# Projecting Hyena's streams in three fp32r products of parts, with the transposes ahead of the last gate panel

**Trace summary.** The page is one execution under the profiler, slowest core; times in us unless marked ns, Lnnn a source line. Parts: engine busy times, 40 slices in busy tenths (PEclk is TensorE's granted clock), DMA queues, the critical chain, the costliest instruction groups (busy, mean ns, idle before and its releaser), DMA issues.

```text
span 1979.3 us, 30300 instructions
## 1 busy us (share of the span) xinstructions
PE 1767.2 (89%) x13286; PEld 1313.4 (66%) x13286; DVE 825.8 (42%) x1300; ACT 638.8 (32%) x964; POOL 107.2 (5%) x102
## 2 busy tenths in 40 slices
PE   7999999999999999999998879968778888969595
PEld 6989899999988899997586543423334554424141
DVE  4689566554698556553624430100103542101011
ACT  5686445445685345541301220000001341000001
POOL 6100000006000000000001000000000000000000
PEclk9999999999999999999998989979889898989797
DMA  6444455555343445646142089999999139999996
GB/s 222 128 150 139 143 158 184 201 184 196 127 150 112 166 158 171 203 141 184 64 184 82 0 343 425 426 424 425 425 422 390 57 143 382 425 425 425 425 425 280
DMA packets 149739, 480.77 MB, mean 243 GB/s; under 512 B 6369, under 2 KB 117288, under 8 KB 125993
## 3 DMA queue, kind: packets, MB, share of 16 engines
q1 hardware_dynamic: 148329, 476.28, 63.2%
q0 software_dynamic: 864, 1.45, 0.4%
q10 hardware_dynamic: 416, 1.11, 0.2%
HBM read 477.77 MB, written 1.05 MB: 242 GB/s over the span
## 4 chain that ended last, share of the span: by engine, by line
PE 71%; DVE 11%; DMA 10%; SPq 3%; ACT 3%; issue 2%; POOL 0%; DVEq 0%; ACTq 0%
PE psum L1460 14%; PE psum L545 11%; PE psum L546 11%; PE psum L547 11%; DMA more_ring<-in_exp_w_down 9%; PE psum L1033 4%; PE psum L1485 3%; PE psum L1244 3%; SPq L164 3%; PE psum L1048 2%; DVE ring_lo L2243 2%; PE psum L1431 2%; PE psum L1509 2%; PE psum L1159 1%; PE psum L1129 1%
## 5 line engine op out<-in xcount | busy, mean ns | idle before, releaser
L2243 DVE TENSOR_TENSOR ring_lo<-ring,w_hi 128x1024 fp32r<-128x1024 f32 (+1 forms) x236 | 276.9, 1187 | 217.3 <-ACT w_hi L1625 216.9
L1625 ACT ACTIVATE w_hi<-ring 128x1024 fp32r<-128x1024 f32 (+3 forms) x268 | 263.3, 1001 | 287.2 <-PE psum L547 243.8
L1460 PE MATMUL psum<-more_ring,xT 128*32 128x256 f32 x2016 | 235.1, 510 | 1.1 <-DMA more_ring<-in_exp_w_up 1.1
L545 PE MATMUL psum<-xT_hi,w_hi 128*128 128x256 f32 x736 | 213.6, 290 | 9.1 <-DVE xT_lo L2285 7.3
L546 PE MATMUL psum<-xT_lo,w_hi 128*128 128x256 f32 x736 | 210.0, 285 | 0.0
L547 PE MATMUL psum<-xT_hi,ring_lo 128*128 128x256 f32 x736 | 209.9, 285 | 0.0
L1460 PEld LDWEIGHTS psum<-more_ring,xT 128*32 128x32 f32 x2016 | 99.2, 117 | 123.9 <-issue 107.2
L1485 PE MATMUL psum<-more_ring,low 128*32 128x512 f32 x624 | 111.6, 739 | 57.2 <-DMA more_ring<-in_exp_w_down 55.9
L545 PEld LDWEIGHTS psum<-xT_hi,w_hi 128*128 128x128 f32 x736 | 142.8, 194 | 15.5 <-issue 7.2
L545 PE MATMUL psum<-x_hi,w_hi 128*128 128x256 f32 x512 | 144.2, 282 | 0.0
L545 PE MATMUL psum<-hid_hi,w_hi 128*128 128x256 f32 x512 | 143.7, 281 | 0.0
(11 more groups left out here) (450 smaller groups left out, 2917.7 us busy)
## 6 DMA issues: line engine op xcount, KB each, us to landing
more_ring<-in_exp_w_down SPq DMA_DIRECT2D x44, 1536.0 KB, 37.2
more_ring<-in_exp_w_gate SPq DMA_DIRECT2D x42, 1536.0 KB, 29.5
more_ring<-in_exp_w_up SPq DMA_DIRECT2D x42, 1536.0 KB, 29.9
ring<-in_w_in SPq DMA_DIRECT2D x26, 1536.0 KB, 6.7
ring<-in_exp_w_gate SPq DMA_DIRECT2D x22, 1536.0 KB, 30.3
ring<-in_exp_w_up SPq DMA_DIRECT2D x22, 1536.0 KB, 35.0
ring<-in_w_up SPq DMA_DIRECT2D x20, 1536.0 KB, 7.1
ring<-in_w_down SPq DMA_DIRECT2D x16, 1536.0 KB, 6.9
```

What stands on the lines that cost most here:

```text
L545: pe.matmul(o, w[0], x[0], start=start, stop=False, skip_group_check=shared)
L1460: last = pe.matmul(o[32 * j:32 * j + 32, b, 0:256], k.xgT[:, r0 + r, 32 * e:32 * e + 32], u[:, r, j:E_FF:3], start=r0 + r == 0, stop=r0 + ...
L1625: a.activation(hi, u, ACT.Copy).then_inc(*k.whi.up(n))
L2243: eng.tensor_tensor(lo, u, hi.bitcast(F32), ALU.subtract).then_inc(*k.wlo(n).up(n))
```

**Old kernel.**

- runs: 1974.65, 1983.1, 1984.53 us
- median: 1983.1 us
- the profiled execution, own time: 1980.54 us
- its span, first to last instruction: 1979.3 us
- busy shares of the span: PE 89%, PEld 66%, DVE 42%, ACT 32%, POOL 5%
- mean granted clock of the matrix engine: 0.954 of 2.4 GHz
- Hyena's panels, first to last product: 991.93 to 1054.34 us

**Reference program.**

```python
u = rms_norm_2(h, mix_norm_g[i])
proj = u @ hy_w_in[j]                                  # 256 x 1024 by 1024 x 2560
main_in, cq = proj[..., :3 * D_MAIN], proj[..., 3 * D_MAIN:]     # D_MAIN = 768
uc = sum(up[:, j:j + T] * short_w[j] for j in range(HY_SHORT))   # three taps along the rows
x1, x2, v = jnp.split(uc, 3, axis=-1)
for o, gate in enumerate((x1, x2)):
    z = gate * (long_conv(z, k_fft[:, o]) + skip[o] * z)         # z = v at first
```

**Modification.** The six panels and `cq` are now multiplied in parts as in the first block. Their 20 pieces join the list of pieces (`block2` is the number of the first). The normed streams, transposed, are made as a high part `hT_hi` by ScalarE (eight tiles, `act_turned_hi`) and a low part `hT_lo` by VectorE (eight tiles, `dve_turned_lo`) instead of one float32 `xT`. High parts of weights have five places of their own: three lie over `xv`, which isn't written yet, two over `xn`; from piece 15 on only the two in `xn` are used in turn (`hy_place`, `hy_before`). `HY_SPLIT` says which pieces ScalarE and VectorE split ahead of their work on each panel. The transposes of v and x1 now stand ahead of the last panel, and so do their copies: ScalarE's behind the copy of the fifth panel, VectorE's ahead of the fifth panel's taps.

```diff
+def hy_place(m):
+    return m % PIECES if m < 15 else 3 + (m - 15) % 2
+def hy_before(m):
+    return m - PIECES if m < 15 else m - 2
+HY_SPLIT = ((5, 6, 7), (8, 9, 10), (11, 12, 13), (14,), (15, 16), (17, 18, 19))
...
+        self.hT_hi = Room(nc, xT_at).take("hT_hi", [P, ND, T], F32R)
+        self.hT_lo = Room(nc, r.at).take("hT_lo", [P, ND, T], F32R)
...
+        rooms = [Room(nc, a) for a in (r.at, r.at + 4 * D, r.at + 8 * D, xn_at, xn_at + 4 * D)]
+        self.w2_hi = [a.take(f"hy_hi{j}", [P, D], F32R) for j, a in enumerate(rooms)]
...
+        self.block2 = len(self.pieces)
+        for c0 in HY_ORDER:
+            pieces("hyT", c0, ("hyT", c0), 384)
+        pieces("cq", 0, ("cq", 0), 256)
...
+def pe_project_parts(k, key, cols, x_key=None):
+    pe, ps = k.nc.tensor, k.ps
+    o = ps.take(pe, *key)
+    for c in range(cols // P):
+        q = k.first[key] + c
+        whi, wlo, _ = k.piece(q)
+        pe.wait_ge(*k.wlo(q).at(q))
+        for d in range(ND):
+            if c == 0 and x_key:
+                pe.wait_ge(*(k.xlo.at(x_key, d) if d % 4 < 3 else ps.dve("turn", x_key, d // 4).at("turn", x_key, d // 4)))
+            last = pe_passes(pe, spot(o, c), (whi[:, d, :], wlo[:, d, :]), (k.hT_hi[:, d, :], k.hT_lo[:, d, :]),
+                             d == 0, d == ND - 1)
+        s, event = k.done(q)
+        last.then_inc(*s.up(*event))
+    ps.give(*key)
...
     pe_turned(k, "hy")
-    for c0 in HY_ORDER:
-        pe_project_T(k, ("hyT", c0), ("hyT", c0), "hy", 384)
+    for c0 in HY_ORDER[:-1]:
+        pe_project_parts(k, ("hyT", c0), 384, "hy" if c0 == HY_ORDER[0] else None)
     for g in (8, 4, 0):
         i = ps.take(pe, "xv", g)
...
         ps.give("xv", g)
+    pe_project_parts(k, ("hyT", HY_ORDER[-1]), 384)
...
     pe_spectrum(k, 0)
-    pe_project_T(k, ("cq", 0), ("cq", 0), "hy", 256)
+    pe_project_parts(k, ("cq", 0), 256)
...
+def act_turned_hi(k, key, gain):
...
+        for j in range(4):
+            c = 4 * h + j
+            i = a.activation(k.hT_hi[:, c, :], o[:, j // 2, (j % 2) * T:(j % 2) * T + T], ACT.Copy, scale=gain[:, c:c + 1])
+            if j % 2:
+                i.then_inc(*k.xhi.up(key, 2 * h + j // 2))
...
-    act_turned(k, "hy", k.gains("mix_norm_g_2", 0))
+    n = k.block2
+    act_hi(k, n)
+    act_turned_hi(k, "hy", k.gains("mix_norm_g_2", 0))
+    for j in range(1, PIECES):
+        act_hi(k, n + j)
     for c0 in HY_ORDER:
+        if c0 == HY_ORDER[-1]:
+            for g in (8, 4, 0):
+                key = ("xv", g)
+                act_copy(k, key, k.xv[:, 0, g * P:(g + 4) * P], ps.of(*key)[:, 0, :], ps.full(*key).at(*key))
+        for m in HY_SPLIT[HY_ORDER.index(c0)]:
+            act_hi(k, k.block2 + m)
         key = ("hyT", c0)
         act_copy(k, key, k.uT[:, c0:c0 + 3, 1:T + 1], tiles(ps.of(*key))[:, 0:3, :], k.ring.used.at(*key))
...
+def dve_turned_lo(k, key, gain):
...
+            if j % 2 == 0:
+                v.wait_ge(*k.xhi.at(key, 2 * h + j // 2))
+            i = v.scalar_tensor_tensor(out=k.hT_lo[:, c, :], in0=o[:, j // 2, (j % 2) * T:(j % 2) * T + T], scalar=gain[:, c:c + 1],
+                                       in1=k.hT_hi[:, c, :].bitcast(F32), op0=ALU.mult, op1=ALU.subtract)
...
-    dve_turned(k, "hy", k.gains("mix_norm_g_2", 0))
+    n = k.block2
+    lo_piece(k, v, n)
+    dve_turned_lo(k, "hy", k.gains("mix_norm_g_2", 0))
+    for j in range(1, PIECES):
+        lo_piece(k, v, n + j)
     for c0 in HY_ORDER:
+        for m in HY_SPLIT[HY_ORDER.index(c0)]:
+            lo_piece(k, v, k.block2 + m)
+        if c0 == HY_ORDER[-2]:
+            for g in (8, 4, 0):
+                key = ("xv", g)
+                dve_copy(k, key, k.xv[:, 1, g * P:(g + 4) * P], ps.of(*key)[:, 1, :], ps.full(*key).at(*key))
         dve_conv(k, c0)
```

More of the change, by code:

```diff
@@ L308, in memory @@
         self.x = r.take("x", [P, NT, D])
+        xT_at = r.at
         self.xT = r.take("xT", [P, ND, T])
+        xn_at = r.at
         self.xn = r.take("xn", [P, NT, D])
@@ L507, in piece @@
         rows, cols = a.stop - a.start, b.stop - b.start
-        hi = self.w_hi[:, n % PIECES, 0:rows * cols].rearrange("p (a b) -> p a b", a=rows)
+        place = self.w_hi[:, n % PIECES, :] if n < self.block2 else self.w2_hi[hy_place(n - self.block2)][:, :]
+        hi = place[:, 0:rows * cols].rearrange("p (a b) -> p a b", a=rows)
         return hi, self.ring.view(unit, self.ring_lo)[:, a, b], self.ring.view(unit)[:, a, b]
@@ L1595, in act_turned @@
                 i.then_inc(*ps.act("turn", key, h).up("turn", key, h))
+def act_turned_hi(k, key, gain):
+    a, ps = k.nc.scalar, k.ps
+    for h in range(2):
+        o = ps.of("turn", key, h)
+        a.wait_ge(*ps.full("turn", key, h).at("turn", key, h))
+        for j in range(4):
[3 more added lines that the diff above has]
+                i.then_inc(*k.xhi.up(key, 2 * h + j // 2))
 def act_x_part(k, stage, l, g, gain):
@@ L1621, in act_hi @@
     a.wait_ge(*k.ring.got(k.pieces[n][0]))
-    if n >= PIECES:
-        s, event = k.done(n - PIECES)
+    if n >= PIECES and (n < k.block2 or n >= k.block2 + PIECES):
+        s, event = k.done(n - PIECES if n < k.block2 else k.block2 + hy_before(n - k.block2))
         a.wait_ge(*s.at(*event))
@@ L1910, in act_mlp @@
             act_x_part(k, "in", l + 1, g, k.gains("norm_mix", l + 1))
-        if q + j + PIECES < len(k.pieces):
+        if q + j + PIECES < k.block2:
             act_hi(k, q + j + PIECES)
@@ L2018, in act_hyena @@
     meet(k, a, 3)
-    act_turned(k, "hy", k.gains("mix_norm_g_2", 0))
-    for c0 in HY_ORDER:
+    n = k.block2
[3 more added lines that the diff above has]
+        act_hi(k, n + j)
+    for c0 in HY_ORDER:
+        if c0 == HY_ORDER[-1]:
[4 more added lines that the diff above has]
+            act_hi(k, k.block2 + m)
         key = ("hyT", c0)
         act_copy(k, key, k.uT[:, c0:c0 + 3, 1:T + 1], tiles(ps.of(*key))[:, 0:3, :], k.ring.used.at(*key))
-    for g in (8, 4, 0):
-        key = ("xv", g)
-        act_copy(k, key, k.xv[:, 0, g * P:(g + 4) * P], ps.of(*key)[:, 0, :], ps.full(*key).at(*key))
     a.wait_ge(*k.conv.at(11))
@@ L2197, in dve_turned @@
                 i.then_inc(*ps.dve("turn", key, h).up("turn", key, h))
+def dve_turned_lo(k, key, gain):
+    v, ps = k.nc.vector, k.ps
+    for h in range(2):
+        o = ps.of("turn", key, h)
+        for j in range(4):
+            c = 4 * h + j
+            if j % 2 == 0:
+                v.wait_ge(*k.xhi.at(key, 2 * h + j // 2))
+            i = v.scalar_tensor_tensor(out=k.hT_lo[:, c, :], in0=o[:, j // 2, (j % 2) * T:(j % 2) * T + T], scalar=gain[:, c:c + 1],
+                                       in1=k.hT_hi[:, c, :].bitcast(F32), op0=ALU.mult, op1=ALU.subtract)
+            i.then_inc(*(k.xlo.up(key, c) if j < 3 else ps.dve("turn", key, h).up("turn", key, h)))
 def dve_x_lo(k, stage, l, c, gain):
@@ L2749, in dve_mlp @@
                     dve_x_lo(k, "in", l + 1, b, k.gains("norm_mix", l + 1))
-        if q + j + PIECES < len(k.pieces) and k.pieces[q + j + PIECES][3] == "dve":
+        if q + j + PIECES < k.block2 and k.pieces[q + j + PIECES][3] == "dve":
             lo_piece(k, v, q + j + PIECES)
@@ L2917, in dve_hyena @@
     v.wait_ge(*k.vstep.last())
-    dve_turned(k, "hy", k.gains("mix_norm_g_2", 0))
-    for c0 in HY_ORDER:
+    n = k.block2
[3 more added lines that the diff above has]
+        lo_piece(k, v, n + j)
+    for c0 in HY_ORDER:
+        for m in HY_SPLIT[HY_ORDER.index(c0)]:
[4 more added lines that the diff above has]
+                dve_copy(k, key, k.xv[:, 1, g * P:(g + 4) * P], ps.of(*key)[:, 1, :], ps.full(*key).at(*key))
         dve_conv(k, c0)
-    for g in (8, 4, 0):
-        key = ("xv", g)
-        dve_copy(k, key, k.xv[:, 1, g * P:(g + 4) * P], ps.of(*key)[:, 1, :], ps.full(*key).at(*key))
     dve_filtered(k, 0)
```

**After the run.** New time over old: 0.9946, so faster.

The changed kernel took **1971.7 us** (median of five runs, 1967.68 to 1973.45), the kernel before 1983.1 beside it: a ratio of 0.9946, with a 95% interval from 0.992 to 0.9972. On another chip, with nine runs against fourteen, it was 1971.08 us and 0.9957, from 0.994 to 0.9974. So by the medians the change is worth 8 to 11 us, of the 14.9 that the sum gave.

A forecast was written before the change was run, and what follows sets the result against it. The prediction took the stage to be bound by the matrix engine with two holes in it; its terms, -11.0 + 1.9 + 0.5 - 3.6 - 2.7 = -14.9 us, gave a forecast of 1968 us, range 1959 to 1980.

The forecast's parts named there:

- 1, the panels: Six panels: 144 f32 products become three fp32r products each, 51.4 us for 62.4, -11.0 us.
- 2, the start: Start of the panels: splits of the first weight piece and the streams delay the first two pieces, +1.9 us.
- 3, the feed: Splits feeding the panels keep up, except piece 17's low part, 0.5 us late behind a convolution on VectorE, +0.5 us.
- 4, the transposes ahead: Ahead of the first spectrum: with transposes before the last panel, the 3.56 us wait for copies goes, -3.6 us.
- 5, the first spectrum's clock: First spectrum: without the hole ahead of it the clock stays up, 10.56 us instead of 13.26, -2.7 us.
- 6, the cross queries: Between spectrum and inverse: cross queries' products fall from 7.07 to 5.7 us, but other engines set the time, 0.
- The loads are not hidden: Rival, panels: every product pays its 0.19 us weight load, +15.3 us in all, 1998 us; chance 0.02.
- The clock takes back part: Rival: lower-clock stretches at the start, spectrum and inverse cut the gain to 8.4 us, 1974.7 us; chance 0.14.
- VectorE becomes the bound: Rival, panels: the matrix engine waits for VectorE's low parts and convolutions, +8.8 us, 1992 us; chance 0.06.
- The gain is taken up later: Rival, expert stage: its end hangs on transfers not started by the matrix engine's release, sum 0, 1983 us; chance 0.08.

The follow-up runs named there:

- the filled kernel: Changed kernel plus useless products: cross queries' second piece multiplied twice, four f32 products in the memory's attention; 1960.51 us (0.9895), again 1968.08 us (0.9932).
- the kernel before with its later holes filled: Kernel before plus four useless f32 products ahead of the inverse and four in the attention; 1981.4 us, ratio 1.0007.
- The move alone: Kernel before with only the transposes of v and x1 and their copies put ahead of the last panel, products still f32; 1978.06 us, ratio 0.9978.
- two products: Changed kernel without the third product (streams' low part by weights' high part) of each panel step; 66.78 us from the transposes to the inverse.

**Why the prediction was right, and where it was wrong.**

The time, the range and the sign were right: 1971.7 lies 3.7 us above the forecast of 1968. It lies only 1.5 us under the 1973.2 that the prediction set for "faster", and the second measurement's 8.3 us less (1979.37 - 1971.08) would not reach the 9.9 us behind that bound. By its steps, with the stretch free of spells on both sides (146.8 us before, 134.0 for the filled kernel, whose every stretch up to the inverse is that of the changed one), the change is worth **12.8 us**:

| term | forecast | measured | from |
|---|---|---|---|
| 1, the panels | -11.0 | -11.2 | 55.12 - 0.52 - 0.29 - 2.62 of transposes - 0.44 of the first piece's spacing = 51.25, against 62.41 |
| 2, the start | +1.9 | +1.6 | 2.91 - 2.28, the spacing (995.00 - 991.74 - 8 x 0.353 = 0.44), the wait of 0.52 |
| 3, the feed | +0.5 | +0.3 | the wait ahead of piece 17 |
| 4, the transposes ahead | -3.6 | -3.6 | no wait ahead of the spectrum |
| 5, the first spectrum's clock | -2.7 | 0 or -2.7 | 13.26 in one profile of before, 10.56 in the other two, and in the kernel before with its later holes filled |
| 6, the cross queries | 0 | 0 | 19.51 us from spectrum to inverse, before and after |

Terms 1 to 4 and 6 came out within 0.3 us each, and their sum, -12.2, within 0.6. The step of 0.353 us inside a piece lies beside the down stage's 0.354 and the output projection's 0.360: the first block's pace could be carried over, and the loads of 0.19 us are hidden here as there, so the rival *The loads are not hidden* is out. The rule I set against it is only one of two sentences there: the Trainium skill, "TensorE: Matmul & The Clock Gate", Part 3, "The mechanism", also says that a load is pulled ahead of products in flight when it goes to a background weight buffer, and with that the rows agree.

**What failed is Term 5**, and with it the sum's link from one profile to the median. It took the spell behind the 3.56 us of the earlier trace rows for a property of that hole. The move alone shows the hole's own worth: 90.4 us to the inverse in the two profiles of before that have no spell (2.28 + 68.6 + 19.5), 86.6 with the move, 3.8 less, which is Term 4's 3.6 and 0.2 more. The 2.7 us were saved between the two profiles compared, not between the two kernels: the hole brought its spell in one of four profiles, so that on average its end is worth an estimated 0.7 us. That the first two profiles differ by nearly the same 12.7 us (151.18 - 138.47) is luck: the 4.39 us of spells in the one are set off by 4.51 in the other, of which no term had the attention's 2.8.

*The clock takes back part* was the rival to look at, in mechanism though not in place. It put the new spells at the start and in the spectrum, where the changed kernel has none in either profile; one came in the attention, some 35 us behind the cross queries' last product at 1062.71, the last that the change touches. Both profiles of the changed kernel lose 4.2 to 4.5 us there and in the inverse (60.93 and 60.60 against 56.42). 12.8 less that is 8.3 to 8.6: the second measurement's 0.9957 of 1979.37 us is 8.5 less, and the first's 10.7 has it in its interval (5.6 to 15.9). With the holes filled it doesn't come, and the gain over the kernel before, as it was, is 0.0068 of 1980.7, 13.5 us (10.7 to 16.4), which agrees with the 12.8.

*VectorE becomes the bound* didn't come about, though VectorE is next in line: ahead of piece 17 VectorE's queue is on the chain for 7.3 us (1036.55 to 1043.88), and with two products it bounds. *The gain is taken up later* is out: behind the release nothing differs by kernel.

**What stays open** is what makes a spell come. Behind the same holes in the attention (1.68, 1.69, 0.83 and 0.57 us) it came in six of seven profiles of kernels with any part of the change in them and unfilled holes, the move alone among them, and in none of the three of before. By the kernels' text the work there and in the 20 us ahead of it is the same in all ten; whether something further back decides it, or chance, was not tried. That filling prevents it rests on three profiles with none; the fourth, of the kernel before, can't tell, as that had none unfilled either. That the filled kernel is faster than the unfilled one is likely and not settled, as the intervals (0.9917 to 0.9946 and 0.994 to 0.9974) touch.

**What to carry to other kernels.**

Before a term is priced from a slow stretch of one profile, look whether that stretch is slow in a second profile of the same kernel: only waits, and the pace at full clock, repeated here to 0.05 us. When a product becomes cheaper by splitting its operands, the splits go into some engine's queue; list what stands behind them there, since the split of the next stage's second piece turned a hole of 3.56 us into 5.01. Two edits that meet in one queue are worth more together (12.8 us) than apart (3.8 and, freed of its spells, 6.8).

**What the runs showed of the hardware.**

The matrix engine's clock fell behind holes of the same length in some executions and not in others, at the same place more often behind longer ones, as far as such small counts tell. Ahead of the inverse, a hole of 0.3 to 0.6 us brought no spell in four profiles, one of 2.05 in one of four, one of 3.4 in four of five, and one of 7.05 in the one there is; ahead of the spectrum, one of 3.6 in one of four, and one of 5.01 in the one there is. Each of these spells cost 1.7 to 3.0 us. Length isn't all that differs between these holes: ahead of the one of 2.05 us the cross queries were f32 products, ahead of those of 3.4 products of parts. The Trainium skill, "TensorE: Matmul & The Clock Gate", "Why this matters for your kernels", asks to avoid idle gaps from a certain length on between bursts of products; in these runs no length divides the holes with a spell from those without: one of 2.05 us was enough once, and one of 3.60 wasn't.

Products whose result nobody reads cost no time here: eight instructions in the attention, and half of the cross queries made twice, lengthened no stretch (19.52 us to the inverse, 56.42 to the release), and in the three profiles of the changed kernel that have them the clock stood at full level in both places.
